# Gate products of two tiles moved from a scan to the sum that follows it

## What was changed

With `LATE_Z`, the scan of tiles 1 to 3 makes `z` for its first tile alone and multiplies only that tile by it. A new head of the sum of tiles 2 and 3 loads the third part of each group's `wg` again, makes `z` of both tiles in one bank, takes Silu of it, multiplies both tiles in one instruction and then takes their sums of squares. The sums of squares get a place of their own, as they now live longer. The shares of the gathers and three weights of the merging of streams are new. `LATE_S`, which would do the same for the short convolution, is 0, and its code isn't reached; it is left out below.

```diff
-SX = 1.8
+SX = 1.6
-CX = 5.3
-CY = 4.4
+CX = 5.1
+CY = 4.9
-ARENA = 18144
+ARENA = 18124
+LATE_Z = 1
+LATE_S = 0
-QUOTA = {('query', 2): 108, ('top', 3): 72, ('attend', 0): 128, ('heads', 0): 66, ('wout', 0): 53, ('attend', 2): 20, ('heads', 2): 10, ('wout', 2): 8, ('feed', 0): 13, ('feed', 0, 0): 39, ('feed', 0, 1): 23, ('feed', 0, 2): 50, ('down', 0, 0): 25, ('down', 0, 1): 130, ('top', 2): 3, ('query', 1): 10, ('feed', 0, 3): 21, ('top', 0): 0, ('mixer', 1, 0): 0, ('mixer', 1, 1): 33, ('mixer', 1, 2): 34, ('mixer', 1, 3): 31, ('mixer', 1, 4): 28, ('mixer', 1, 5): 31, ('mixer', 1, 6): 35, ('mixer', 1, 7): 27, ('mixer', 1, 8): 3, ('late', 1): 5, ('sum', 1): 22, ('late', 2): 9, ('sum', 2): 74, ('top', 1): 5}
+QUOTA = {('defer', 2): 20, ('query', 2): 108, ('top', 3): 57, ('attend', 0): 111, ('heads', 0): 86, ('wout', 0): 55, ('attend', 2): 27, ('heads', 2): 11, ('wout', 2): 3, ('feed', 0): 15, ('feed', 0, 0): 44, ('feed', 0, 1): 18, ('feed', 0, 2): 37, ('down', 0, 0): 36, ('down', 0, 1): 122, ('top', 2): 3, ('query', 1): 10, ('feed', 0, 3): 21, ('top', 0): 0, ('mixer', 1, 0): 0, ('mixer', 1, 1): 34, ('mixer', 1, 2): 25, ('mixer', 1, 3): 24, ('mixer', 1, 4): 23, ('mixer', 1, 5): 34, ('mixer', 1, 6): 22, ('mixer', 1, 7): 32, ('mixer', 1, 8): 11, ('late', 1): 14, ('sum', 1): 20, ('late', 2): 17, ('sum', 2): 68, ('top', 1): 5}
...
+def gated_chunks(q):
+
+    nt = group(*SCANS[q])[0]
+    return 1 if q and LATE_Z else nt
...
+def plan_deferred(pl, A):
+
+    pl.stage = ("defer", 2)
+
+    def gated(g):
+        pl.load(("wgl", g), A["wg"][g, 2], 2048, ("pe", "lz", g))
+        pl.take(("lz", g), "hi", ("act", "lzkeep", g))
+        pl.add("lz", g, p=2 * mmc(256))
...
+    units = []
+    for j in range(8):
+        if LATE_Z:
+            units.append(((lambda j=j: gated(j)), (lambda j=j: (pl.add("lzkeep", j), pl.add("lyz", j, v=vc(512)))),
+                          (lambda j=j: pl.add("lyss", j))))
...
+    for product, emptied, after in units:
+        product()
+        emptied()
+        yield True
+        if after is not None:
+            after()
...
 def plan_sum(pl, A, q):
     nt, nr, off, first = columns_of(q)
+    if q == 2:
+        yield from plan_deferred(pl, A)
     pl.stage = ("late", q)
...
+                elif kind == "lz":
+                    g = u[1]
+                    m = M[1]
+                    wt = weights("wgl", g)
+                    b = ps(*u)
+                    for c in range(2):
+                        for k in range(8):
+                            x = mm(b[:, 256 * c:256 * c + 256], m["uT"][:, k, 128 + 128 * c:256 + 128 * c],
+                                   wt[:, 256 * k:256 * k + 256], k == 0, k == 7)
+                    x.then_inc(*pe.up(*u))
...
+                elif kind == "lzkeep":
+                    g = u[1]
+                    b = bank[pl.bank["lz", g][0]]
+                    if g > 1:
+                        w.wait_ge(*dve.at("lyz", g - 2))
+                    w.wait_ge(*pe.at("lz", g))
+                    e.activation(S[2][f"g1{g % 2}"].rearrange("p a b -> p (a b)"), b[:, 0:512], ACT.Silu
+                                 ).then_inc(*act.up(*u))
+
+                elif kind == "lyss":
+                    g = u[1]
+                    w.wait_ge(*dve.at("lyz", g))
+                    for k in (1, 2):
+                        w.wait_ge(*act.last())
+                        e.activation(junk[:, 0:256], yh_of(1, k, g), ACT.Square, accum_out=M[1]["ss"][:, k, g:g + 1]
+                                     ).then_inc(*act.up(*u))
...
-                        w.wait_ge(*act.at("z", q, g, k // 2))
+                        if k < gated_chunks(q):
+                            w.wait_ge(*act.at("z", q, g, k // 2))
+                            then()
+                            e.tensor_tensor(yc, yc, m[f"zs{g % 2}"][:, k, :], MUL).then_inc(*dve.up("yz", q, g, k))
+
+                elif kind == "lyz":
+                    g = u[1]
+                    yc = M[1]["yh"][:, g, 256:768]
+                    w.wait_ge(*act.at("lzkeep", g))
+                    w.wait_ge(*dve.at("yin", 1, g, 2))
+                    e.tensor_tensor(yc, yc, S[2][f"g1{g % 2}"].rearrange("p a b -> p (a b)"), MUL
+                                    ).then_inc(*dve.up(*u))
...
                 elif kind == "ynorm":
                     _, q, part = u
                     nt, nr, off, first = columns_of(q)
-                    w.wait_ge(*act.at("yss", scan_of(q), 7 if part else 6))
+                    if q == 2 and LATE_Z:
+                        w.wait_ge(*act.at("lyss", 7 if part else 6))
+                    else:
+                        w.wait_ge(*act.at("yss", scan_of(q), 7 if part else 6))
```

More of the change, by code:

```diff
@@ L161, in first_column, with short_columns @@
     return max(0, group(*SCANS[q])[1] - back)
+def gated_chunks(q):
+    nt = group(*SCANS[q])[0]
+    return 1 if q and LATE_Z else nt
+def short_columns(q):
+    nt, m0, n, nr, chunks = group(*SCANS[q])
+    return (128, 128) if q and LATE_S else (n, nr)
 def scan_of(s):
@@ L240, in decay @@
         pl.add("decay", q, p=nc_ * 0.1, v=0.5)
+    nz, ns = gated_chunks(q), short_columns(q)[0]
     def short_units(j):
@@ L249, in product @@
                                                 0: ("dve", "short", q, j)}[s_])
-            pl.add("sprod", q, j, s_, p=mmc(n))
+            pl.add("sprod", q, j, s_, p=mmc(ns))
         return [(lambda: product(2), lambda: pl.add("keepx", q, j), None),
-                (lambda: product(1), lambda: pl.add("times", q, j, v=5 * vc(n)), None),
-                (lambda: product(0), lambda: pl.add("short", q, j, v=vc(n)), None)]
+                (lambda: product(1), lambda: pl.add("times", q, j, v=5 * vc(ns)), None),
+                (lambda: product(0), lambda: pl.add("short", q, j, v=vc(ns)), None)]
     def group_units(g):
@@ L264, in zproduct @@
             if half == 0:
-                pl.load(("wg", q, g, 2), A["wg"][g, 2], 2048, ("pe", "zprod", q, g, (nt - 1) // 2))
+                pl.load(("wg", q, g, 2), A["wg"][g, 2], 2048, ("pe", "zprod", q, g, (nz - 1) // 2))
             pl.take(("zprod", q, g, half), "lo", ("act", "z", q, g, half))
-            pl.add("zprod", q, g, half, p=min(2, nt - 2 * half) * mmc(256))
+            pl.add("zprod", q, g, half, p=min(2, nz - 2 * half) * mmc(256))
         def unit(s_):
@@ L274, in zunit @@
             return (lambda: zproduct(half), lambda: pl.add("zkeep", q, g, half), None)
-        return [unit(s_) for s_ in range(4)] + [zunit(half) for half in range((nt + 1) // 2)]
+        return [unit(s_) for s_ in range(4)] + [zunit(half) for half in range((nz + 1) // 2)]
     def pipeline(units, begin):
@@ L317, in across @@
                 yield True
-            pl.add("state", q, g, c, v=vc(256) * (3 if k is not None else 1))
-            if k is not None:
+            pl.add("state", q, g, c, v=vc(256) * (1 if k is None else 3 if k < nz else 2))
+            if k is not None and k < nz:
                 yield True
@@ L342, in plan_scan, with short @@
     pl.add("phase", ("scanned", q))
+def plan_deferred(pl, A):
[4 more added lines that the diff above has]
+        pl.add("lz", g, p=2 * mmc(256))
+    def short(j, s_):
+        if s_ == 2:
+            pl.load(("wscl", j, 0), A["wsc"][j, :, 0:2048], 2048, ("pe", "ls", j, 1))
+        elif s_ == 0:
+            pl.load(("wscl", j, 1), A["wsc"][j, :, 2048:3072], 1024, ("pe", "ls", j, 0))
+        pl.take(("ls", j, s_), "lo", {2: ("act", "lskeep", j), 1: ("dve", "lstimes", j),
+                                      0: ("dve", "lsshort", j)}[s_])
+        pl.add("ls", j, s_, p=mmc(256))
+    units = []
[3 more added lines that the diff above has]
+                          (lambda j=j: pl.add("lyss", j))))
+        if LATE_S:
+            units.append(((lambda j=j: short(j, 2)), (lambda j=j: pl.add("lskeep", j)), None))
+            units.append(((lambda j=j: short(j, 1)), (lambda j=j: pl.add("lstimes", j, v=5 * vc(256))), None))
+            units.append(((lambda j=j: short(j, 0)), (lambda j=j: pl.add("lsshort", j, v=vc(256))), None))
+    for product, emptied, after in units:
[4 more added lines that the diff above has]
+            after()
 def plan_sum(pl, A, q):
     nt, nr, off, first = columns_of(q)
+    if q == 2:
+        yield from plan_deferred(pl, A)
     pl.stage = ("late", q)
@@ L815, in scan_parts @@
             nc_ = len(chunks)
-            wide_ = [(f"xc{i}", [128, 4, n]) for i in range(2)] + [(f"zs{i}", [128, nt, 256]) for i in range(2)]
+            wide_ = [(f"xc{i}", [128, 4, n]) for i in range(2)] + [(f"zs{i}", [128, gated_chunks(q), 256]) for i in range(2)]
             parts = [("ss", [128, nt, 8])] + [(f"xp{i}", [128, 3 + n]) for i in range(3)]
@@ L845, in build @@
             arena = sbx(pm, "arena", [128, ARENA])
-            held = sbx(pm, "held", [128, 96])
+            held = sbx(pm, "held", [128, 120])
             free = eidxT[:, :, :].rearrange("p a b -> p (a b)").bitcast(F32)
@@ L851, in build @@
```

(71 more changed lines are left out.)

## What the kernel has to compute

```python
z, xs, bs, cs, dt, sb, sc, sx, gates = jnp.split(u @ w_in[l], split_idx, axis=-1)
...
y = ssd_chunked_scan(...)
y = y + xh * d_skip
y = group_rmsnorm(y * jax.nn.silu(z), norm_g, SSD_N_GROUPS)   # 8 groups of 256
y_ssd = y @ w_out
g = jax.nn.sigmoid(gates)
merged = g[..., :D_MODEL] * y_ssd + g[..., D_MODEL:] * y_sc
h = h + merged @ w_o[l]
u = rmsnorm(h, ln_ffn[l]) * valid
...
s = jnp.einsum('thjd,hjkd->thjk', q, sub_keys)     # q = xb @ w_q, in 8 heads and 2 halves
# 16 best of each half, then 16 best sums of the two: eidx (row, head, 16), weights g
act = gelu(einsum('td,thkd->thk', xb, expert_u[eidx]))
out = einsum('thk,thkd->td', g * act, expert_v[eidx])
```

## Where the time went without the edit

| | |
|---|---|
| median of 3 runs | 2484.16 us (2475.38 to 2486.59) |
| the profiled execution, its time and span | 2487.35 us, span 2485.4 us |
| TensorE busy | 2194.4 us (88%) |
| VectorE busy | 1495.6 us (60%) |
| ScalarE busy | 637.0 us (26%) |
| gathers of expert rows | 147456 packets, 536.94 MB, 55.3% of the DMA engines' span |
| weights and inputs | 43664 packets, 290.46 MB, 31.0% |
| loads of `wg` | 48, 1024.0 KB each, 7.1 us to landing |
| chain that ended last | PE 64%, DMA 13%, DVE 13%, issue 4% |

### Profiler output for the unedited kernel

One profiled execution on the slowest core, in us unless ns is written; L12 is line 12 of the kernel. 1 busy time (PEld: TensorE's weight loads), 2 busy tenths in 40 slices (PEclk: granted clock), 3 DMA queues, 4 the chain that ended last, 5 costly groups with the idle time before them and its releaser, 6 DMA issues.

```text
span 2485.4 us, 29756 instructions
## 1 busy us (share of the span) xinstructions
PE 2194.4 (88%) x11080; PEld 1556.4 (63%) x11080; DVE 1495.6 (60%) x3443; ACT 637.0 (26%) x1798; POOL 1015.3 (41%) x1028
## 2 busy tenths in 40 slices
PE   7999988999999898899677772489899999898898
PEld 7999866777776786786632162233377555347595
DVE  3442049999999535975936388920177777865110
ACT  6663224555555402100100020020122000002310
POOL 0000003555565220453666766667634556650000
PEclk9999999999999899999889986699988999998899
DMA  6666746999999695899999999999998999997384
GB/s 230 214 217 222 260 155 241 384 373 368 348 382 351 232 389 209 331 413 413 411 411 409 409 362 411 411 409 410 410 373 315 412 412 412 411 377 294 108 316 166
DMA packets 191840, 831.39 MB, mean 335 GB/s; under 512 B 21440, under 2 KB 21696, under 8 KB 159952
## 3 DMA queue, kind: packets, MB, share of 16 engines
q0 software_dynamic: 147456, 536.94, 55.3%
q1 hardware_dynamic: 43664, 290.46, 31.0%
q10 hardware_dynamic: 576, 2.10, 0.2%
HBM read 827.31 MB, written 2.10 MB: 334 GB/s over the span
## 4 chain that ended last, share of the span: by engine, by line
PE 64%; DMA 13%; DVE 13%; issue 4%; POOL 3%; ACT 3%; DVEq 0%; ACTq 0%
PE ps L1079 63%; DVE rows L2456 5%; DMA rows<-in_pu,eidx 5%; DMA rows<-in_pv,eidxT 5%; POOL rows L1051 3%; DMA rows<-in_pv,eidx 2%; DVE h L2480 1%; DVE ps L2480 1%; DMA wr<-in_wgate 1%; PE ps L1435 1%; DMA wr<-in_wo 0%; PE ps L1190 0%; ACT arena L1739 0%; DMA wr<-in_wso 0%; ACT arena L1564 0%
## 5 line engine op out<-in xcount | busy, mean ns | idle before, releaser
L1051 POOL DMA_INDIRECT rows<-in_pu,eidx x512 | 485.6, 948 | 875.8 <-DVE arena L2082 378.3
L1079 PE MATMUL ps<-arena,wr 128*128 128x128 f32 (+4 forms) x3968 | 764.3, 352 | 28.8 <-DVE arena L2185 9.5
L1079 PEld LDWEIGHTS ps<-arena,wr 128*128 128x128 f32 x3968 | 602.2, 194 | 168.8 <-issue 26.9
L2456 DVE CUSTOM_DVE_ANT_0 rows<-rows,ps 128x1024 f32<-128x1024 f32 x512 | 602.2, 1216 | 52.2 <-DMA rows<-in_pu,eidx 47.9
L1051 POOL DMA_INDIRECT rows<-in_pv,eidx x256 | 284.9, 1113 | 235.2 <-DVE h L2480 156.2
L1079 PE MATMUL ps<-hT,wr 128*128 128x128 f32 (+2 forms) x1600 | 355.1, 384 | 2.2 <-ACT hT L1564 1.3
L1079 PEld LDWEIGHTS ps<-hT,wr 128*128 128x128 f32 x1600 | 258.0, 197 | 95.9 <-issue 3.3
L1051 POOL DMA_INDIRECT rows<-in_pv,eidxT x256 | 244.6, 955 | 116.1 <-issue 67.2
L1079 PE MATMUL ps<-rows,wz 128*32 128x512 f32 x1024 | 221.0, 614 | 45.4 <-DMA rows<-in_pv,eidxT 44.0
L1079 PE MATMUL ps<-wr,arena 128*128 128x256 f32 (+2 forms) x704 | 181.9, 413 | 2.8 <-ACT arena L1611 1.0
L2480 DVE SCALAR_TENSOR_TENSOR h<-rows,wgt,h 128x1024 f32<-128x1024 f32 x132 | 169.0, 1280 | 19.8 <-DMA rows<-in_pv,eidx 18.9
(11 more groups left out here) (369 smaller groups left out, 2289.2 us busy)
## 6 DMA issues: line engine op xcount, KB each, us to landing
wr<-in_wg SPq DMA_DIRECT2D x48, 1024.0 KB, 7.1
wr<-in_wgu SPq DMA_DIRECT2D x33, 1024.0 KB, 8.0
wr<-in_wgate SPq DMA_DIRECT2D x24, 1024.0 KB, 7.2
wr<-in_wso SPq DMA_DIRECT2D x24, 1024.0 KB, 6.6
wr<-in_wq SPq DMA_DIRECT2D x16, 1152.0 KB, 8.3
wr<-in_wsc SPq DMA_DIRECT2D x16, 1024.0 KB, 7.1
wr<-in_wqku SPq DMA_DIRECT2D x15, 1024.0 KB, 8.0
wr<-in_wdn SPq DMA_DIRECT2D x14, 1024.0 KB, 7.9
```

The costliest lines, as they stand in the source:

```text
L1051: e.indirect_dma_start(ring[slot_of[i]], None, A[table], bass.IndirectOffsetOnAxis(ap=index[:, t, k:k + 1], axis=0)).then_inc(gathered[slo ...
L1079: return e.matmul(o, l, r, start=start, stop=stop, skip_group_check=True)
L2456: e.tensor_tensor_reduce(row, row, wide[:], 1.0, 0.0, MUL, ADD, dots[:, k:k + 1]).then_inc(*dve.up(*u))
```

## On the chip

Run time went up by 0.71%.

The changed kernel takes 2500.01 us (median of 10 runs, 2497.14 to 2505.8) against 2483.64 us before (10 runs, 2475.38 to 2488.85): a ratio of 1.0071, 95% interval 1.0057 to 1.0085. The prediction was 2,464 us.

What follows compares the result with a forecast made beforehand. TensorE, VectorE and the DMA engines were taken to bound the scan together, and the DMA engines the stretch from about 1,020 us. From 2483.64 us, 25 us earlier less some 5 us gave 2,464 us, range 2,440 to 2,487.

Steps and rivals of the forecast that it cites:

- The scan ends about 25 us earlier: Scan of tiles 1 to 3: with fewer products, multiplications and expert rows it was to end about 25 us earlier.
- several engines hold the scan at once: Scan's steady stretch: TensorE busy all of the time, VectorE some 57 of 60 us, DMA engines 98 to 99%.
- 128 matmuls at 379 ns are 48.5 us: Gate products leaving the scan: 128 matmuls of 256 columns, at 379 ns each, 48.5 us of TensorE.
- They return in the lull: After the scan, while tile 1's keys are chosen: the products' 48.5 us return where DMA engines idle some 34 us.
- The held-back rows of tile 0 fit into it: After the scan: tile 0's held-back rows, together with the added loads, fit into some 34 us of idle DMA time.
- A start of tile 1's gathers 25 us earlier carries to the end: From about 1,020 us, with DMA engines full: the 25 us earlier start carries through, less some 5 us.
- The loads: Sum of tiles 2 and 3: eight added weight loads, 8.4 MB or 20 us, mostly fit idle DMA time.
- The way to the other side: After the scan: TensorE delays the tile choices, early start lost, loads' 20 us added: 2,504 us; slower by over 0.5%: 0.13.

## Review

### Why the prediction was wrong

**The main cause.** The gate products were moved from the scan to a stretch that had no room for them on TensorE. There they take 58.4 us of TensorE, between the two sums, beside the choice of tile 1, and hold up the list of that tile's experts by 16.4 us (83.5 us after the sum of tile 1 in place of 67.0). With seven eighths of these products left out, all loads kept and the order unchanged, the kernel took 2481.83 us in place of 2500.01, and the list came after 66.8 us. The move costs these 18 us; and the shorter scan did not pay for them, as its lead was taken up by other work that was also only put off (the last rows of tile 0) or that now comes ahead of tile 1's first row.

**"The scan ends about 25 us earlier": right, and too small.** One step went from 57.6 to 50.5 us, and the sum of tile 1 ended 32.7 us earlier. That several engines hold the scan at once was right too. With the old shares of gathers and the old weights for merging the streams, and the gate products moved all the same, TensorE was busy for 53.86 of 60 us in the scan in place of 60.00, VectorE for 57.62, and the scan was not shorter at all. So the lead came with the new shares, which deal 17 expert rows out of the scan, or with the new weights; no run parts the two.

**"128 matmuls at 379 ns are 48.5 us": mis-sized.** One product stands in the trace as two records that overlap, so neither the count in the source nor the mean duration of a record gives the time. Busy time by group does: 256 records, 58.4 us, and some 7 us for each of the eight groups. The row that the 379 ns came from gives nearly that, 64.1 us for 288 records, so 57 us for 256.

**"They return in the lull": the step that failed.** The forecast took the products to be nearly free there and put some 5 us for them and for loads that don't fit; they cost 18 us. Its sum read the lull off the DMA engines alone, at 0.44 for 40 us, and left to a rival that TensorE was already nearly full. TensorE was busy for 99.8 of the 120 us from 940 to 1,060 us in the kernel before, so 20 us were free and 58.4 us came. The choice of tile 1 is a chain of products, scores and searches; the instructions of the sum stand between its links on every engine. VectorE waited 25.2 us in all for the Silu of a gate, six times, while the search stood behind it. With the multiplications written one unit later this wait fell to 3.3 us, but the wait for scores rose from 3.2 to 17.9 us, and the kernel took 2492.57 us: of the delay of the list, about half is VectorE standing still in order, and the other half, which also goes when the products are left out, is best read as TensorE coming late to the scores.

**"The held-back rows of tile 0 fit into it": they fit the DMA engines and not the order.** The first row of tile 1 is worked up 31.3 us after its list in place of 7.0. In between VectorE ends tile 0, 12.5 us, and searches for the next part of the list, 11.6 us, which in the kernel before came for the most part behind the first row. The 31.3 us are the same when the products are left out, and that kernel only matched the one before. Dealing ten rows to the sum of tile 1 brought the gap to 7.7 us and made that sum 18.7 us longer; the kernel took 2510.7 us.

**"A start of tile 1's gathers 25 us earlier carries to the end": it did not come about.** The lead of 32.7 us, less 16.4 for the list and 24.3 from list to first row, is a lag of 8.0 us. It is not made up behind it: the DMA engines move 413 GB/s from 1,060 to 1,200 us in both kernels, and 400 before and 399 after from 1,100 to 2,200 us. The Trainium skill, page "Perfetto Trace Analysis", section "Roofline", puts the ceiling of a core's 16 DMA engines at about 435 GB/s; the 413 GB/s of these two traces stay below it. The first row is only a mark, though. Over the seven kernels with the move the time rises with what is left to move at 1,100 us: 509.8 MB and a span of 2478.8 us with an eighth of the products, 509.9 and 2482.5 with the loads cut as well, 512.7 and 2489.4 with the multiplications later, 513.8 and 2492.6 with the loads alone cut, 514.6 and 2496.4 as changed, 521.1 and 2512.1 with ten rows sooner, 535.3 and 2551.2 with the old shares. The kernel before, with 508.6 MB and 2485.4 us, stands some 10 us above this row. Its profiled execution, at 2487.35 us, was 3.7 us above its median of 2483.64; the rest is open.

**The loads: right.** With 7.3 of their 8.4 MB left out the kernel took 2498.2 us, not measurably less than 2500.01.

**The way to the other side was named and given too little weight.** It was put as TensorE delaying the choice of tile 1, at 2,504 us, with a chance of 0.13 for a time slower by over 0.5%, and that is nearly the time measured. Its sum was right by luck, since it took the loads for the 20 us that the products cost.

### What to carry to other kernels

Work that is moved out of a full stretch has to be paid where it goes, so read that stretch for every engine that the work needs, and for the chain that runs there, before calling it a lull: idle DMA engines say nothing of TensorE. On engines that work in order, an instruction put between the links of a chain lends the chain its own wait; leaving out the work and keeping the order, in a run of its own, shows at once whether the work or its place costs. And take the time of a moved group from its busy time, as counts from the source and mean durations of overlapping records can both be off.

### What the runs showed of the hardware

With less to do, TensorE waited more and was granted a lower clock. With seven eighths of the gate products left out, 957 to 969 us ran at a mean of 0.58, behind waits for loads, and 32 records of the choice took 6.06 us there; the like group of the changed kernel took 3.73 us. First the kernel with few products, then the changed kernel:

```profile
957.00:969.00 12.00, 8.57 (x41) 7.68 (x42) 7.01 (x17) 0.98 (x2) 0.00 (x0) 0.58 0.48 200
962.50 6.06 PE L1135 MATMUL ps<-rows,wr 128*128 128x128 f32 x32 [3.23 <-DMA wr<-in_wq]
```

```profile
975.33 3.73 PE L1135 MATMUL ps<-rows,wr 128*128 128x128 f32 x32
```

Later TensorE waited for ScalarE twice, 12.0 us up to 999.0 us and 11.8 us up to 1024.8 us, and the windows of the kernel with few products show

```profile
980.00:1000.00 20.00, 7.96 (x63) 7.64 (x62) 17.18 (x56) 8.08 (x19) 8.78 (x8) 0.78 0.92 367
...
1020.00:1040.00 20.00, 12.81 (x56) 10.29 (x56) 16.42 (x38) 12.45 (x29) 9.99 (x10) 0.76 0.70 239
```

Both stretches ran at 1.00 in the changed kernel, where TensorE was busy for 20.00 and 19.13 of the 20 us; here it was busy for 7.96 and 12.81, and 0.78 and 0.76 are means of stretches at 2.4 and at 1.2 GHz. The Trainium skill, page "TensorE: Matmul & The Clock Gate", section "Part 1: The HAM clock gate", says that the throttled state is the default and that activity releases it; these rows agree. So leaving out work gave back less than its time: TensorE's busy time over the program fell by 37.9 us (2202.1 to 2164.2), where seven eighths of 58.4 us are 51.1; how much of the difference is the clock's is not shown. The other surprise is how little bytes weighed: 7.3 MB less moved the time by 1.8 us, within the intervals, in a kernel whose DMA engines are busy for most of its span.
